# Small levels of a triangular inverse as 32x32 diagonal tiles, and seams with weights fetched ahead and sums in halves

**Profiler page.** The page is one execution under the profiler, slowest core; times in us unless marked ns, Lnnn a source line. Parts: engine busy times, 40 slices in busy tenths (PEclk is TensorE's granted clock), DMA queues, the critical chain, the costliest instruction groups (busy, mean ns, idle before and its releaser), DMA issues. The chain is left out here.

```text
span 3647.3 us, 55768 instructions
## 1 busy us (share of the span) xinstructions
PE 3336.8 (91%) x22086; PEld 3032.4 (83%) x22086; DVE 1271.2 (35%) x2434; ACT 699.8 (19%) x1424; POOL 1016.9 (28%) x619
## 2 busy tenths in 40 slices
PE   8998768898989769999999999998889899999998
PEld 7998546565656559999999999997659899999998
DVE  6712535555555533300004216112553500003123
ACT  1101334443444321200001102001320300001011
POOL 3542111211122024233333242331336133333220
PEclk9999889899988779999999999998779999999999
DMA  4122332323233560111111112111113011111111
GB/s 131 46 46 56 109 111 82 91 81 94 81 89 85 173 232 24 41 46 46 46 46 46 48 41 81 47 46 30 47 43 115 24 46 46 46 46 47 48 48 67
DMA packets 327512, 247.87 MB, mean 68 GB/s; under 512 B 28368, under 2 KB 322009, under 8 KB 325644
## 3 DMA queue, kind: packets, MB, share of 16 engines
q1 hardware_dynamic: 325956, 234.57, 21.8%
q10 hardware_dynamic: 720, 8.55, 0.6%
q0 software_dynamic: 640, 2.10, 0.2%
HBM read 220.59 MB, written 45.63 MB: 73 GB/s over the span
## 5 line engine op out<-in xcount | busy, mean ns | idle before, releaser
L565 PE MATMUL ps<-X_rounded,c_w_hi 128*128 128x344 f32 x2712 | 872.7, 322 | 6.0 <-DVE c_xla L921 5.4
L567 PE MATMUL ps<-X_rounded,c_w_rounded 128*128 128x344 f32 x2712 | 868.3, 320 | 0.0
L566 PE MATMUL ps<-c_xla,c_w_hi 128*128 128x344 f32 x2112 | 674.5, 319 | 0.0
L509 POOL CAST c_w_hi<-c_w 128x1024 fp32r<-128x1024 f32 (+1 forms) x145 | 165.4, 1141 | 1283.8 <-DMA c_w<-in_w_ffn_gate 710.2
L565 PEld LDWEIGHTS ps<-X_rounded,c_w_hi 128*128 128x128 f32 x2712 | 509.6, 188 | 8.7 <-issue 6.6
L567 PEld LDWEIGHTS ps<-X_rounded,c_w_rounded 128*128 128x128 f32 x2712 | 509.3, 188 | 0.0
L566 PEld LDWEIGHTS ps<-c_xla,c_w_hi 128*128 128x128 f32 x2112 | 398.1, 189 | 0.7 <-issue 0.2
L511 POOL TENSOR_TENSOR c_w_rounded<-c_w,c_w_hi 128x1024 fp32r<-128x1024 f32 (+1 forms) x145 | 387.1, 2670 | 11.6
L565 PE MATMUL ps<-c_f_hi,c_w_hi 128*128 128x344 f32 x1056 | 342.9, 325 | 12.6 <-DVE c_f_lo L987 12.4
L567 PE MATMUL ps<-c_f_hi,c_w_rounded 128*128 128x344 f32 x1056 | 340.8, 323 | 0.0
L566 PE MATMUL ps<-c_f_lo,c_w_hi 128*128 128x344 f32 x1056 | 339.1, 321 | 0.0
(11 more groups left out here) (501 smaller groups left out, 5468.6 us busy)
## 6 DMA issues: line engine op xcount, KB each, us to landing
X<-in_cache_nsa_kv SPq DMA_DIRECT2D x256, 192.0 KB, 2.4
c_w<-in_w_ffn_gate SPq DMA_DIRECT2D x44, 512.0 KB, 3.8
c_w<-in_w_ffn_up SPq DMA_DIRECT2D x44, 512.0 KB, 3.8
c_w<-in_w_ffn_down SPq DMA_DIRECT2D x32, 704.0 KB, 4.7
v_packed<-in_cache_nsa_kv SPq DMA_DIRECT2D x256, 64.0 KB, 2.5
in_even_w<-in_w_in_even SPq DMA_DIRECT2D x52, 256.0 KB, 3.1
c_w<-in_w_in_odd SPq DMA_DIRECT2D x50, 256.0 KB, 3.3
x_spilled<-H ACTq DMA_DIRECT2D x2, 4128.0 KB, 13.4
```

Source lines behind the costliest of these rows:

```text
L509: pool.tensor_copy(whi, wraw).then_inc(w_split, 1)
L565: pe.matmul(dst, whi, xhi, start=first, stop=False)
L566: pe.matmul(dst, whi, xlo, start=False, stop=False)
L567: return pe.matmul(dst, wlo, xhi, start=False, stop=last)
```

**Old kernel.**

| | before |
|---|---|
| median time | 3650.86 us |
| profiled execution | 3649.13 us, span 3647.3 us |
| TensorE busy (matmuls) | 3336.8 us, 91%, 22,086 instructions |
| VectorE, ScalarE, GpSimd busy | 1271.2, 699.8, 1016.9 us |
| mean granted TensorE clock | 0.936 of full speed |
| even core, 440 to 1225 us of the span | TensorE 667.9, VectorE 429.8, ScalarE 315.5, GpSimd 130.6 us busy |
| end of the sample phase, 1225 to 1338 us | TensorE 71.5 us busy, DMA share 0.67 |
| last 57.3 us | TensorE 46.7, VectorE 26.4 us busy |

**Computes.**

```python
def gated_delta_chunked(q, k, v, g, beta, S0):
    ...
    A = jnp.where(strict, jnp.einsum('bhncd,bhnsd->bhncs', kb, k) * Ldec, 0.0)
    eye = jnp.eye(C, dtype=f32)
    Tm = lax.linalg.triangular_solve(eye + A, jnp.broadcast_to(eye, A.shape), left_side=True, lower=True)
    u = jnp.einsum('bhncs,bhnse->bhnce', Tm, v * beta[..., None])
    w = jnp.einsum('bhncs,bhnsd->bhncd', Tm, kb * jnp.exp(gam)[..., None])
    ...

def layer_norm(x, g, b, eps=1e-5):
    xf = x.astype(f32)
    mu = jnp.mean(xf, -1, keepdims=True)
    var = jnp.mean(jnp.square(xf - mu), -1, keepdims=True)
    return ((xf - mu) * lax.rsqrt(var + eps) * g.astype(f32) + b.astype(f32)).astype(x.dtype)

# each mixer: x <- layer_norm(ALPHA * x + mixed @ w_out); each FFN: x <- layer_norm(ALPHA * x + swiglu(x))
```

**Change tried.** Four pieces. (1) In the even core, levels 0 to 4 keep A, the inverse and its transpose as 32x32 diagonal tiles (`A32`, `D32`, `DT32`, `PS32`), 32 columns a head; level 4 writes back into full tiles that GpSimd has cleared. (2) A chain's first weight block is loaded and split in the phase before it. (3) A norm's sum of squares over 8 blocks is three halving sums and not a reduction, and one centring comes sooner. (4) In the last norm GpSimd sums blocks 0 to 5 while the last products run, and a row tile's mean is 3 matmuls ahead of the transposes and not 8 behind them.

```diff
+SMALL_LEVELS = 5
 ...
     def fold(nm, c):
         sums = sums_a if nm is na else sums_b
+        sq = nm.rows[:, :, cols(c)]
         v.wait_ge(nm.squared, c + 1)
-        v.tensor_reduce(sums[:, c, :], nm.rows[:, :, cols(c)].rearrange("p k n -> p n k"), AX.X,
-                        ALU.add).then_inc(nm.folded, 1)
+        v.tensor_tensor(sq[:, 0:4], sq[:, 0:4], sq[:, 4:8], ALU.add).then_inc(nm.halved, 1)
+        v.wait_ge(nm.halved, 2 * c + 1)
+        v.tensor_tensor(sq[:, 0:2], sq[:, 0:2], sq[:, 2:4], ALU.add).then_inc(nm.halved, 1)
+        v.wait_ge(nm.halved, 2 * c + 2)
+        v.tensor_tensor(sums[:, c, :], sq[:, 0], sq[:, 1], ALU.add).then_inc(nm.folded, 1)
 ...
     def turn(n):
 ...
-        for k in range(KD):
-            mm = pe.transpose(...)
-        mm.then_inc(turned, 1)
         if n:
             pe.wait_ge(row_centred, n)
-        for k in range(KD):
-            mm = pe.matmul(r.ps[0:rows, 0, n:n + 1], r.X[:, k, n * P:n * P + rows], r.ones_d[:, 0:1],
-                           start=(k == 0), stop=(k == KD - 1))
-        mm.then_inc(row_mean, 1)
+        pe.wait_ge(summed_b, (13, 13, 14, 14, 14, 15, 15, 15, 15)[n])
+        cut = slice(n * P, n * P + rows)
+        parts = (flat_sums[:, cut], r.X[:, 6, cut], r.X[:, 7, cut])
+        for q, part in enumerate(parts):
+            mm = pe.matmul(r.ps[0:rows, 0, n:n + 1], part, r.ones_d[:, 0:1], start=(q == 0), stop=(q == 2))
+        mm.then_inc(row_mean, 1)
+        for k in range(KD):
+            mm = pe.transpose(...)
+        mm.then_inc(turned, 1)
 ...
+            centre(na, 0)
             add_out(20, 6, 1)
-            centre(na, 0)
 ...
     def masked(c, lv):
-        pool.tensor_tensor(AM[:, lv % 2], AT[:], level[:, lv, :].unsqueeze(1).to_broadcast([P, 4, P]),
-                           ALU.mult).then_inc(am_ready, 1)
+        if lv < SMALL_LEVELS:
+            pool.tensor_tensor(AM32[:, lv % 2], A32, level32[:, lv, :].unsqueeze(1).to_broadcast([P, 4, 32]),
+                               ALU.mult).then_inc(am_ready, 1)
+        else:
 ...
+            pool.memset(Dm[:], 0.0)
+            pool.memset(DT[:], 0.0).then_inc(cleared, 1)
 ...
+    def each32(b, lhs, rhs):
+        pe.sem_inc(ordered, 1)
+        for h in H4:
+            for g in range(4):
+                at_ = slice(32 * g, 32 * g + 32)
+                mm = pe.matmul(bank32(b)[at_, h, :], lhs[at_, h, :], rhs[at_, h, :], start=True, stop=True)
+        return mm
 ...
         elif k == 4:
-            for h in H4:
-                mm = pe.transpose(bank(6)[:, h, :], AM[:, 0, h, :], r.ident[:])
-            mm.then_inc(p_ready, 1)
+            each32(6, AM32[:, 0], ident32).then_inc(p_ready, 1)
         elif k <= 16:
 ...
-                each(p_bank(lv), AM[:, lv % 2], Dm).then_inc(p_ready, 1)
+                if lv < SMALL_LEVELS:
+                    each32(p_bank(lv), AM32[:, lv % 2], D32).then_inc(p_ready, 1)
+                else:
+                    each(p_bank(lv), AM[:, lv % 2], Dm).then_inc(p_ready, 1)
 ...
+                if lv < SMALL_LEVELS:
+                    each32(d_bank(lv), DT32, PS32).then_inc(d_ready, 1)
+                    each32(p_bank(lv), PS32, DT32).then_inc(dt_ready, 1)
 ...
         # VectorE: A32 from four diagonal blocks (k == 3); updates of 128 x 4 x 32 below level 4, and at level 4
+        for g in range(4):
+            at_ = slice(32 * g, 32 * g + 32)
+            mm = v.tensor_tensor(own(Dm, g), D32[at_], bank32(d_bank(lv))[at_], ALU.subtract)
 ...
         # sample phase and GLA phase: the next chain's block 0
+            for dst, src in first_load:
+                sp.dma_start(first_raw[dst], src).then_inc(first_in, 16)
+            pool.wait_ge(first_in, 16 * len(first_load))
+            pool.tensor_copy(first_hi[:], first_raw[:]).then_inc(first_split, 1)
+            pool.wait_ge(first_split, 1)
+            pool.tensor_tensor(first_lo[:], first_raw[:], first_hi[:].bitcast(F32), ALU.subtract)
 ...
         # chain: blocks 1 to 7 are fetched and split as before, block 0 is there
-        pe.wait_ge(w_split_o, 2)
         for k in range(KD):
             pe.wait_ge(h_split, k + 1)
             for c in range(NB):
-                mm = three(r.ps[:, c, 0:CW], o_hi[:, 0, k, :], o_lo[:, 0, k, :], h_hi[:, k, cols(c)],
+                mm = three(r.ps[:, c, 0:CW], o0_hi[:, k, :], o0_lo[:, k, :], h_hi[:, k, cols(c)],
                            H8lo[:, k, cols(c)], k == 0, k == KD - 1)
```

More of the change, by code:

```diff
@@ L59, in constants @@
         level[:, lv] = (row // (2 * s) == col // (2 * s)) & (row // s % 2 == 1) & (col // s % 2 == 0)
+    own32 = i[:, None] // 32 * 32 + np.arange(32)[None, :]
+    small = [np.take_along_axis(level[:, lv], own32, 1) for lv in range(SMALL_LEVELS)]
+    level = np.concatenate(small + [level[:, lv] for lv in range(SMALL_LEVELS, LEVELS)]
+                           + [np.take_along_axis(ident, own32, 1)], 1)
     upper = (i[:, None] <= i[None, :]).astype(np.float32)
@@ L373, in __init__ @@
         self.ln, self.rows, self.low = ln, rows, low
[L374 to L377, removed]
+        (self.totalled, self.mean_ready, self.centred, self.squared, self.halved, self.folded, self.var_ready,
+         self.logged, self.rstd_ready, self.scaled, self.rounded, self.low_ready) = [
+            nc.alloc_semaphore(tag + s) for s in (
+                "_totalled", "_mean_ready", "_centred", "_squared", "_halved", "_folded", "_var_ready", "_logged",
+                "_rstd_ready", "_scaled", "_rounded", "_low_ready")]
 def chain_phase(nc, r, layer, tag, lay, load_out, reload, odd=None):
@@ L412, in chain_phase @@
         o_hi = at("o_w_hi", [P, 3, KD, P], F32R, lay["o_hi"])
+        o0_hi, o0_lo = r.first_hi, r.first_lo
         F, Flo = at("f", [P, KF, N], F32, 0), at("f_lo", [P, KF, N], F32R, 0)
@@ L422, in chain_phase @@
         sums_b = at("sums_b", [P, NB, CW], F32, KD)
+        flat_sums = sums_b[:].rearrange("p c n -> p (c n)")
         flat_f, flat_h1 = [t[:].rearrange("p k n -> p (k n)") for t in (F, H1)]
@@ L451, in fetch_out @@
             def fetch_out(n):
-                if n >= 3:
+                if n >= 4:
                     sp.wait_ge(product_o, 3 * (n - 2))
+                s = (n - 1) % 3
                 for dst, src in load_out(n):
-                    sp.dma_start(o_raw[:, n % 3][dst], src).then_inc(w_in_o[n % 3], 16)
+                    sp.dma_start(o_raw[:, s][dst], src).then_inc(w_in_o[s], 16)
             def fetch_up(n):
@@ L480, in fetch_odd @@
                     sp.dma_start(raw[:, KH * s:KH * s + KD][dst], src).then_inc(w_in_p[s], 16)
-            for n in range(3):
+            for n in range(1, 4):
                 fetch_out(n)
@@ L487, in _ @@
                 fetch_up(n)
-            for n in range(3, KD):
+            for n in range(4, KD):
                 fetch_out(n)
@@ L513, in split_out @@
             def split_out(n):
-                s = n % 3
-                split(w_in_o[s], 16 * len(load_out(n)) * (n // 3 + 1), w_split_o, n, o_hi[:, s], o_raw[:, s], o_lo[:, s])
+                s, turns = (n - 1) % 3, (n - 1) // 3 + 1
+                split(w_in_o[s], 16 * len(load_out(n)) * turns, w_split_o, n - 1, o_hi[:, s], o_raw[:, s], o_lo[:, s])
             def split_up(n):
@@ L553, in _ @@
                 split_down(n)
-                if odd and n >= 13:
+                if n >= 13:
                     collect(evicted_d, 3 * KD, sums_b, summed_b, n - 12)
-            if odd:
-                for m in range(4, 6):
-                    collect(evicted_d, 3 * KD, sums_b, summed_b, m)
+            for m in range(4, 6):
+                collect(evicted_d, 3 * KD, sums_b, summed_b, m)
             for n in range(n_odd):
@@ L594, in out @@
                 for k in rows:
-                    mm = three(r.ps[:, 3 * (n % 2) + c, 0:CW], o_hi[:, n % 3, k, :], o_lo[:, n % 3, k, :],
+                    mm = three(r.ps[:, 3 * (n % 2) + c, 0:CW], o_hi[:, (n - 1) % 3, k, :], o_lo[:, (n - 1) % 3, k, :],
                                h_hi[:, k, cols(c)], H8lo[:, k, cols(c)], k == 0, k == KD - 1)
@@ L608, in _ @@
             for n in range(1, 6):
-                pe.wait_ge(w_split_o, 2 * n + 2)
+                pe.wait_ge(w_split_o, 2 * n)
                 for c in range(NB):
                     out(n, c)
+            pe.wait_ge(w_split_o, 12)
+            out(6, 0)
             pe.wait_ge(w_split_o, 14)
-            out(6, 0)
-            pe.wait_ge(w_split_o, 16)
             out(7, 0)
@@ L707, in turn @@
                     pe.wait_ge(row_shaped, user[n] + 1)
-                for k in range(KD):
-                    mm = pe.transpose(r.ps[0:rows, tile_bank[n] + k // 4, k % 4 * P:(k % 4 + 1) * P],
-                                      r.X[:, k, n * P:n * P + rows], r.ident[:])
-                mm.then_inc(turned, 1)
                 if n:
                     pe.wait_ge(row_centred, n)
+                pe.wait_ge(summed_b, (13, 13, 14, 14, 14, 15, 15, 15, 15)[n])
```

(102 more changed lines are left out.)

11 lines of the change are left out of this document (8 added, 3 removed).

**Forecast.** TensorE, 91% busy, was taken to set the time almost everywhere. Delta rule -5, seams -11, end -7 and reduction -2 us summed to -25 us, giving 3,626 us, between 3,592 and 3,658.

**Effect.** The edit saved 1.1% of the run time.

The changed kernel takes 3612.32 us (median of 4 runs, 3604.99 to 3618.06) where the kernel before takes 3651.27 us (median of 4): a ratio of 0.9891, with a 95% interval of 0.9863 to 0.9918. The profiled execution took 3604.99 us, the fastest of the four, with a span of 3603.2 us; so the traces differ by 44.1 us where the medians differ by 39.

The account below looks back on a forecast made before the run.

Parts of the forecast that it names:

- The step that failed: Delta rule, five small levels: a product takes about 1 us, as before, plus semaphore; TensorE +10 to +20 us.
- The other half of that step: Delta rule: shorter updates on VectorE and ScalarE take back 15 to 25 us of TensorE's waits; stage net about -5 us.
- The second step that failed: Norms: the reduction of 5.34 us becomes three sums of about 2.7 us, mostly hidden: -2 us.
- The seams: Start of both chains: weights split ahead, TensorE starts about 7 us sooner in each; together -11 us.
- the early load: Before a chain: it competes with cache loads that the sample phase waits for, about 2.5 us.
- The end: Last tiles: a mean goes from 16 instructions and 1.84 us to 6 and about 0.7: -7 us.
- The way to the other side: Small tiles' loads and matmuls don't overlap: product 1.7 us, 104 times +0.6 us, about 3,690 us; slower had chance 0.16.

**Why the prediction came out as it did.**

The forecast was 3,626 us, 25 less than before, with a range of 3,592 to 3,658; measured were 3612.3 us, 39 less. The direction and the range held. Two steps of the sum missed, both by promising too little, and they explain most of the difference.

The largest part of the gain is the even core, whose small levels of the triangular inverse became 32x32 diagonal tiles: 18 us of the stage in the traces. With this stage alone put back it took 843.2 us again, as before, and the whole 3624.85 us, 12.5 more by the medians. I had put it at 5 us, by a wrong mechanism. The step that failed reads that a product of 32 pairs of weight load and matmul "takes about 1 us, as before", from 15 ns for an instruction, so that TensorE would lose 10 to 20 us and only waits would shrink. Measured, a product takes 0.45 us, less than half of the 1.06 us of before, and the delta rule's matmuls fell by 57 us. I had taken the pace from matmuls with 128 rows in four column groups and 256 columns to move; the four diagonal tiles share neither rows nor columns, and they move 32 columns. No run shows which of the two made the pace. The Trainium skill, "TensorEngine Tiling (Array Packing)", section Key Properties, says that different tiles can load weights and multiply in parallel. The trace agrees: matmuls that last 0.19 us each started some 8.4 ns apart.

The other half of that step, that shorter elementwise work takes back 15 to 25 us of TensorE's waits, is half right: the work was needed, but little of its worth was waits. TensorE's idle time in the stage did not fall, it rose from 132.5 to 150.8 us. Yet with the elementwise work alone put back to 512 columns, and TensorE's instructions unchanged, the stage took 854.5 us, 29 more than in the changed kernel, and the whole 38.7 us more by the medians. Only 5 of the 29 us were idle time; 24 were busy time, at a mean clock of 0.84 in place of 0.88. The short products were needed as well. With every product issued twice, 0.83 us for the pair and still less than before the change, the stage took 875.6 us (one execution, which also doubled those instructions). With a long matmul ahead of every product, 1.42 us in all, it took 875.0 us. So neither share stands alone, and how they add up is not settled: with long products, wide elementwise work raised TensorE's idle time by 15 us, and the stage took 872.8 us all the same, as the mean clock was 0.91 and not 0.88 in these two executions. What sets the clock stays open, and so does how much the four cutting operations and the two clears, which the change adds, take back.

The second step that failed is a size: the reduction of 5.3 us that became three sums was called "mostly hidden", worth 2 us, without a reason. With the reduction alone put back, the four stretches that hold the norms grew by 12.2 us, nearly all of the 12.8 that they had gained. The reduction was not hidden: at the first of these sums TensorE had run out of other products and stood idle for it for 5.04 us of its 5.08, and the matmuls behind the wait took 1.51 us, at half clock, where they now take 0.85. The forecast had not looked at what TensorE waited for at that place. The three sums take 2.99 us (1.59, 0.88 and 0.52), near the 2.7 I gave.

The seams, where a chain's first weight block is now loaded and split in the phase before, were right in kind. I gave 7 us a chain, less 2.5 us for the early load; the first products came 7.6 and 6.5 us sooner, and the sample phase, which waits for its caches, is 2.8 us longer. That the 2.5 came so near is luck, as I had taken it from no row, and no run shows that the early load is the reason. One reading was wrong without harm: what was ready 2 us after VectorE began to split the first chain's values (at 1338.29 us) was not half of them but one of eight splits, which together took 15.26 us; the first product needs no more. I missed that the GLA phase, too, grew by 3.2 us where the next chain's weights are loaded and split in it; that its own split work on GpSimd is the reason is likely, and was not tried. Together -8 us for -11.

The end was right by the trace: -9.1 us for -7, with the mean of a row tile at 0.72 us, as forecast, and the first of the last tiles no longer behind its eight transposes. No run put the end or the seams back alone.

The way to the other side, that loads and matmuls of small tiles don't overlap and a product takes 1.7 us, did not come about; the runs with lengthened products show that it would have cost the change its gain (3650.8 us with 1.42 us a product).

**What to carry to other kernels.**

A matmul over block-diagonal data can be worth cutting into 32x32 tiles on the diagonal even where the count of matmuls quadruples, but cut the elementwise work around it as well and measure both at once: here the small products with wide elementwise work lost all of the change's gain (3651.0 us for 3612.3). Ask of a long operation on an engine with idle time whether the busiest engine still has work in that place: five microseconds on VectorE were five on TensorE. And a sum over a strided inner axis can be replaced by halving sums over whole rows, here 2.99 us in place of 5.08. Read the clock beside the busy time: of the 29 us that the wide work cost its stage, 24 were busy time at a lower mean clock.

**What the runs showed of the hardware.**

- Thirty-two pairs of weight load and matmul on four diagonal 32x32 tiles took 0.45 us at full clock (0.65 us at half clock); the last matmul lasts 0.19 us, so a pair starts every 8.4 ns ((0.45 - 0.19) / 31). The Trainium skill, "TensorE: Matmul & The Clock Gate", section Measured speedup vs the span model, has about 4 ns for each further tile; as an estimate from that figure 32 tiles would take 0.31 us. Here each step holds a weight load as well as a matmul, and the measured 0.45 us decides.
- A reduction of 128x2752 over a strided axis took 5.34 us, 1.94 ns an element, and an addition of 128x1376 took 1.59 us, 1.16 ns an element. The Trainium skill, "VectorE: DVE Perf Modes", section The perf-mode tier table, puts both in the same tier for fp32; here the strided one is 1.7 times as slow.
- Doubling the number of small matmuls in the loop put 19.5 us of waits for "issue" ahead of TensorE's matmuls there, where none had been listed (the weight loads there waited 42.0 us for it in the changed kernel and 57.9 with twice as many). TensorE's idle time in the stage did not grow by it: 150.8 and 151.1 us.
- The same TensorE instructions ran at a mean clock of 0.88 in the stage and, with slower masks and updates, of 0.84; over the whole program 0.927 to 0.933 in four executions against 0.917 to 0.925 in ten. With longer products it was the other way round, 0.88 with small and 0.91 with wide elementwise work, in one execution each. The clock also moves without a change: the untouched stage had 0.88 (825.2 us) and 0.86 (830.9 us) in two executions.
